# Rounded high weights of the feed-forward and down stages, begun 32 bytes past a multiple of 128

## The edit

Every `w_high` buffer begins 8 elements (32 bytes) later in `big`. To make room, `hidden_high` and `squares` move up by 32 elements (128 bytes), so that their alignment to 128 bytes stays, and `big` grows by as much. The low weights in the ring, the other stationary sides and the order of all instructions stay.

```diff
+LINE, STEP = 32, 8
...
-        big, big_r = with_rounded("big", [P, 40 * SEQ])
+        big, big_r = with_rounded("big", [P, 40 * SEQ + LINE])
...
-        hidden_high = lambda j: (big_r[:, (24 + 2 * j) * SEQ:(26 + 2 * j) * SEQ] if j < 8 else
+        hidden_high = lambda j: (big_r[:, (24 + 2 * j) * SEQ + LINE:(26 + 2 * j) * SEQ + LINE] if j < 8 else
                                  big2_r[:, (FC + 2 * j - 16) * SEQ:(FC + 2 * j - 14) * SEQ])
...
-        squares = chunks(big, 24, 8)
+        squares = chunks(big[:, LINE:], 24, 8)
...
-        w_high = lambda i: big_r[:, (i % 3) * SLOT:(i % 3 + 1) * SLOT]
+        w_high = lambda i: big_r[:, (i % 3) * SLOT + STEP:(i % 3 + 1) * SLOT + STEP]
```

## The computation

```python
D_MODEL, SEQ, D_FF, DEPTH = 1024, 256, 2816, 2
...
        h2 = rms_norm_2(x, norm2_g[layer])
        x = x + (jax.nn.silu(h2 @ w_ffn_gate[layer]) * (h2 @ w_ffn_up[layer])) @ w_ffn_down[layer]
    return rms_norm_2(x, final_g)
```

## Where the time went without the edit

| what | value |
|---|---|
| time, median of 3 runs | 1289.79 us (1289.6 to 1289.83) |
| profiled execution | 1289.67 us; span in the trace 1287.8 us, mean granted TensorE clock 0.999 |
| TensorE busy | 1261.5 us, 98% of the span |
| chain that ended last | PE 91%, DVE 5%, DMA 2%, ACT 1% |
| cast into the high weights, ACT L2032, x66 | 1911 ns each; idle before 50.2 us, of which 48.2 us until PE |
| subtraction into the ring, DVE L2161, x66 | 2293 ns each; idle before 107.4 us, of which 107.3 us until ACT L2032 |
| 728 to 790 us (down stage of the first layer) | PE busy 62.00 of 62.00 us, granted clock 1.00 |

### Profiler output for the unedited kernel

How to read it: one execution, slowest core, us unless ns; L and a number is a source line. 1 busy time by engine, 2 the same in 40 slices (tenths; PEclk the granted TensorE clock), 3 DMA queues, 4 the chain that set the end, 5 groups by cost and what they waited for, 6 DMA issues and landing times.

```text
span 1287.8 us, 24814 instructions
## 1 busy us (share of the span) xinstructions
PE 1261.5 (98%) x10520; PEld 1141.1 (89%) x10520; DVE 820.2 (64%) x1241; ACT 683.2 (53%) x885; POOL 95.1 (7%) x81
## 2 busy tenths in 40 slices
PE   6999999999999999999999999999999999999997
PEld 5998899889999999999888888999999999888886
DVE  3667766886856867666655545766868657655543
ACT  2555546755856566245544435856566335544432
POOL 0000000000002320230000000001320130000000
PEclk9999999999999999999999999999999999999999
DMA  9867765724544443225555554444433225555452
GB/s 386 295 250 267 258 226 215 252 76 155 179 149 155 143 132 128 68 99 182 178 193 170 192 196 164 164 142 157 160 131 131 68 85 182 179 192 195 165 182 80
DMA packets 35102, 222.93 MB, mean 173 GB/s; under 512 B 3888, under 2 KB 8240, under 8 KB 9264
## 3 DMA queue, kind: packets, MB, share of 16 engines
q1 hardware_dynamic: 31248, 216.23, 47.9%
q10 hardware_dynamic: 3744, 5.11, 1.2%
HBM read 220.28 MB, written 1.05 MB: 172 GB/s over the span
## 4 chain that ended last, share of the span: by engine, by line
PE 91%; DVE 5%; DMA 2%; ACT 1%; issue 1%; SPq 0%; ACTq 0%; DVEq 0%
PE pj L634 61%; PE yv L634 14%; PE sc L634 9%; PE tp L634 4%; DVE ring_rounded L748 2%; PE tp L500 1%; DMA ring<-weights 1%; PE tp L1935 1%; DMA xT<-x_t 1%; DVE att_area L577 1%; DVE big L1898 0%; ACT att_area L531 0%; DVE yT_rounded L1890 0%; DVE scr L1742 0%; DVE scr L1741 0%
## 5 line engine op out<-in xcount | busy, mean ns | idle before, releaser
L748 DVE TENSOR_TENSOR ring_rounded<-ring,w_split 128x2048 fp32r<-128x2048 f32 x108 | 253.1, 2347 | 60.3 <-ACT w_split L739 57.9
L2161 DVE TENSOR_TENSOR ring_rounded<-ring,big_rounded 128x2048 fp32r<-128x2048 f32 x66 | 151.3, 2293 | 107.4 <-ACT big_rounded L2032 107.3
L739 ACT CAST w_split<-ring 128x2048 fp32r<-128x2048 f32 x106 | 201.9, 1905 | 31.9 <-PE pj L634 22.5
L634 PE MATMUL pj<-h_split,w_split 128*128 128x256 f32 x1264 | 174.2, 288 | 0.2 <-ACT w_split L2411 0.2
L634 PE MATMUL pj<-h_split,ring_rounded 128*128 128x256 f32 x1264 | 167.8, 283 | 1.1 <-DVE ring_rounded L748 1.1
L634 PEld LDWEIGHTS pj<-h_split,w_split 128*128 128x128 f32 x1264 | 157.8, 191 | 7.1 <-issue 5.1
L634 PEld LDWEIGHTS pj<-h_split,ring_rounded 128*128 128x128 f32 x1264 | 158.4, 192 | 2.6 <-DVE ring_rounded L748 1.9
L2032 ACT CAST big_rounded<-ring 128x2048 fp32r<-128x2048 f32 x66 | 126.2, 1911 | 50.2 <-PE pj L634 48.2
L634 PE MATMUL pj<-hT_rounded,w_split 128*128 128x256 f32 x1136 | 148.3, 283 | 0.0
L634 PEld LDWEIGHTS pj<-hT_rounded,w_split 128*128 128x128 f32 x1136 | 141.6, 192 | 0.0
L634 PE MATMUL sc<-big_rounded 128*128 128x512 f32 x176 | 68.8, 391 | 0.0
(11 more groups left out here) (374 smaller groups left out, 2139.0 us busy)
## 6 DMA issues: line engine op xcount, KB each, us to landing
ring<-weights SPq DMA_DIRECT2D x180, 1024.0 KB, 4.9
big<-weights SPq DMA_DIRECT2D x20, 1024.0 KB, 7.4
first_block<-biases ACTq DMA_DIRECT2D x26, 192.0 KB, 4.3
first_block<-biases SPq DMA_DIRECT2D x6, 192.0 KB, 10.7
xT<-x_t SPq DMA_DIRECT2D x1, 1024.0 KB, 9.0
out_t<-scr SPq DMA_DIRECT2D x4, 256.0 KB, 2.9
con<-constants SPq DMA_DIRECT2D x1, 897.0 KB, 7.0
aux<-small SPq DMA_DIRECT2D x1, 832.0 KB, 10.3
```

Source lines behind the costliest of these rows:

```text
L634: return nc.tensor.matmul(out, lhsT, rhs, start=start, stop=stop, skip_group_check=True)
L739: act.post(nc.scalar.copy(w_split[:, w % 2], ring[:, in_ring(idx)]), s["w_high"])
L748: dve.post(nc.vector.tensor_tensor(ring_r[:, at], ring[:, at], w_split[:, w % 2].bitcast(F32), ALU.subtract), s["w_low"])
L2161: dve.tell(nc.vector.tensor_tensor(w_low(t, i), w, value(w_high(i)), ALU.subtract), s["ffn_low"])
```

## Forecast, written ahead of the run

TensorE was taken to bound the feed-forward and down stages, each nanosecond on 1056 shifted products adding 1.06 us. From about 1290 us unchanged, or up to 15 us more, it forecast 1290.5 us, between 1287.5 and 1303 us.

## Timing with the edit

The edit hardly moved the run time (+0.43%).

The changed kernel takes 1294.97 us (median of 5 runs, 1294.85 to 1295.77) against 1289.79 us before: 5.2 us slower, a ratio of 1.0043 with a 95% interval of 1.0031 to 1.0055. The profiled execution's span is 1293.0 us against 1287.8 us, with a mean granted TensorE clock of 0.998 against 0.999, and 1.00 throughout these stages in both.

A forecast was written before the change was run, and what follows sets the result against it.

The forecast's parts named there:

- no change as the likeliest case: Feed-forward and down stages: TensorE reads a row at its pace wherever it begins, time about 1290 us; within 0.2%: chance 0.50.
- That TensorE bounds these stages and that nothing else moves onto the path: Feed-forward and down stages: TensorE never waits, 227 ns a product; tens of ns more on cast or subtraction stay hidden.
- That one number matters, the pace of rows that begin off a line: 1056 high-weight products, feed-forward and down stages: only their 227 ns pace matters, each nanosecond 1.06 us of the total.
- The forecast's way to the slow side: High-weight products: 17 lines of 128 bytes instead of 16, up to 14 ns each, 15 us, 1305 us; half-size lines 1297.
- That the 528 products with the low weights keep their pace, as their rows stay: Feed-forward and down stages: 528 products read low weights from the ring and keep their place, as does every stationary side.
- That only these stages are touched: The change acts only on 1056 high-weight products of the feed-forward and down stages, adding no instruction and moving no wait.
- That an even pace shows that aligned rows don't collide with the stationary loads: Feed-forward and down stages: a gain would need such collisions, of which the even pace shows no sign; faster: chance 0.10.

## Looking back

### Why the prediction was right in its range and wrong in its reason

The prediction was 1290.5 us, with no change as the likeliest case, 0.40 for slower and a range of 1287.5 to 1303 us; the kernel took 1294.97 us, 5.2 us (0.43%) more than before. That this lies in the range is luck as far as the reason goes: it is the rest of a loss of 9.2 us and a gain of 4.0 us, and the prediction had the cause of neither.

**The main cause: relative place, not alignment.** The pace of the 512-column products hangs on how far the moving rows begin from the stationary blocks, and the kernel before had all of their tensors at one place within 1024 bytes. The change broke that twice: it moved the high weights by 32 bytes and, by lengthening their buffer, all that lies behind it by 128 bytes. TensorE, which sets the time there without a pause, went from 227 to about 233 ns a product, and the two feed-forward and two down stages lost 9.2 us. With only the buffer lengthened, and every tensor at a multiple of 128, the kernel took 1292.98 us; with only the high weights moved, by 32 bytes 1297.57 us and by 128 bytes, aligned again, 1296.24 us; with everything moved by 32 bytes, misaligned but at the old distances, 1289.62 us against 1289.51 us before. The pace isn't set product by product, though: with only the high weights moved, the feed-forward products with the low weights, whose own operands kept their places within 1024 bytes, slowed from 227 to 231 ns (32 bytes) and 229 ns (128 bytes). In the second case 42 of their 44 runs of eight were back at 226 or 227 ns by the sixth product, so this part is left over from the moved products ahead of them.

- *That TensorE bounds these stages and that nothing else moves onto the path*: right. A slot of 24 products went from 5.44 to 5.59 us of the chain that ended last; the cast and the subtraction stayed at 1905 and 2292 ns (1911 and 2293 ns before).
- *That one number matters, the pace of rows that begin off a line*: this step failed. No such cost shows: with everything moved by 32 bytes, misaligned rows at the old distances ran at 227 ns. The forecast's way to the slow side, that a shifted row touches one more line, gave 1297 us if a line had 64 bytes; the 1297.57 us of the 32-byte move alone agrees with it by chance, as the aligned move of 128 bytes takes 1296.24 us.
- *That the 528 products with the low weights keep their pace, as their rows stay*: wrong. They went from 227 to about 233 ns. Their rows stay, but the stationary sides moved by 128 bytes; with only the buffer lengthened these products are at 232 ns. The diff shows that as a longer buffer, and the prediction took an equal alignment for an equal place.
- *That only these stages are touched*: wrong, and the sum missed a gain. Products of 256 columns with one operand on each side of the lengthened buffer went from 119.90 to 118.67 ns, in the run with only the buffer lengthened too, and stayed at 119.9 ns where it kept its length. The trace has 2895 such steps, so 1.23 ns x 2895 = 3.6 us of the 4.0 us that the rest gained. Loss and gain together are 9.2 - 4.0 = 5.2 us.
- *That an even pace shows that aligned rows don't collide with the stationary loads, so that no gain is to be had*: not borne out for the shorter products, which gained by a distance of 128 bytes.

The Trainium skill, "SBUF — State Buffer", "Who interferes with whom", gives TensorE two independent read ports, one for the moving operand and one for the weight load, and says that only the port pair shared by VectorE and GpSimd causes contention. That would leave the pace alone in all these kernels; the runs disagree, by up to 6 ns on a product when only the distance changes, and the measurement decides. The same page of the Trainium skill, "Operand start alignment", lets an fp32 operand start at any multiple of 4 bytes and says that this is about legality, not speed. It gives no cost; the run with everything 32 bytes later, 1289.62 us against 1289.51 us, shows none.

Why the distance matters is not shown. That TensorE's own two reads meet is the reading that fits: with the buffer lengthened alone neither the high weights nor the low ones in the ring moved in the feed-forward stages, yet their products with the moved activations went to 232 ns. The load of a block begins 2 to 4 ns after the start of the product ahead of it, so one row and the next block are read at once. With the buffer lengthened alone the eighth of eight products with the unmoved activations, beside which a moved block is loaded, took 233.9 ns at the mean (226.7 before), the third 225.5. And among the down products with low weights from whose start to the next start neither VectorE nor ScalarE ran, the mean went from 226.8 (67 products) to 233.4 ns (82) with the change, so these engines aren't needed for it. Only distances of 0, 32, 96 and 128 bytes were tried. A distance of 512 bytes counts as none, as every second stationary block of the kernel before had it; which shorter ones do isn't known.

### What to carry to other kernels

Where TensorE sets the time, count an address change as a change of every product's pace: look where moving and stationary operands lie relative to each other, also those behind a buffer that grows, and compare the starts of neighbouring products over the whole trace, not only in the stage that was edited. A loss and a gain of several microseconds can hide in one small total; if an odd start is needed, moving both operands by the same amount kept the time here (1289.62 us). Which distance is best differed by shape: at 128 bytes 256-column products gained 1 ns and 512-column products lost 6 ns.

### What the runs showed of the hardware that was not expected

- The steady pace has a memory. Differences of successive starts, in ns, show it. In the kernel before, products after a short pause run unevenly and then settle. After the change none of the 44 runs of eight low products in the feed-forward stages settles. With the high weights alone moved, these runs begin unsettled though their operands lie as before: by the sixth product 12 of 44 are back at 226 or 227 ns when the move is 32 bytes, 42 of 44 when it is 128. The last line is one of the 32 that aren't:

```
before, first run after a pause      235 234 235 225 230 236 229
before, a later run                  227 226 227 227 226 227 227 226
after, high weights, hT              231 236 234 231 235 233 234 231
after, low weights, yT               228 237 229 238 229 237 230 237
high weights alone by 32, low, yT    234 229 231 231 236 228 233 231
```

- The parts don't add up: in the four stages the growth alone costs 7.2 us and the 32 bytes alone 8.2 us, both together 9.2 us.
- At the 2.4 GHz level (granted clock 1.00) 226.7 ns is 544 cycles for 512 columns, and 120 ns is 288 cycles for 256: 32 cycles more than there are columns in both, as long as all tensors begin at one place.
